# VectorE evacuates TensorE's transposes ahead of its other work in an attention slot, and gathers the old tile's output over two slots

### What does this kernel compute?

```python
# NSA, 8 heads on one key/value head, blocks of 128 queries
p_cmp = masked_softmax(q @ k_cmp - alibi, ...);  o_cmp = p_cmp @ v_cmp      # 63 compressed keys
imp = weighted sums of p_cmp over heads and neighbours
sel = top_k(where(forced, BIG, imp), 8)                                     # 16 blocks of 64 keys
o_slc = softmax(q @ k_slc[sel] - alibi) @ v_slc[sel]
o_win = softmax(q @ k_win[last 512] - alibi) @ v_win[last 512]
o_a = gate0 * o_cmp + gate1 * o_slc + gate2 * o_win
# stick-breaking, 4 heads, all earlier keys;  sliding window of 128 with sinks, 4 heads
o_b = stick_breaking(q_b, k_b, v_b);  o_c = swa_with_sinks(q_c, k_c, v_c, sinks)
y = g0 * (o_a @ w_branch_a) + g1 * (o_b @ w_branch_b) + g2 * (o_c @ w_branch_c)
x = x + g_a * (y @ w_out)
x = x + g_m * grouped_moe(rmsnorm(x) ...)                                   # top 2 of 16 experts
```

### What does the change do?

VectorE's evacuation moves ahead of the normalisation of the compressed probabilities, the selection and the gathers. The gather of the old tile is split: "rest" (bank 7) in slot 1, "slc" (bank 6) in slot 2, ahead of the importance sums. `o_read` now counts five steps a tile, in the order compressed product, window product, rest, selected product, selected sum.

```diff
@@ gather_output @@
-                    dve.wait_ge(o_read, 4 * n + 1)
+                    dve.wait_ge(o_read, 5 * n + 1)
                 elif what == "win" or what == "slc":
-                    i, b = (0, 7) if what == "win" else (1, 6)
+                    i, b, done = (0, 7, 5 * n + 2) if what == "win" else (1, 6, 5 * n + 4)
...
                     dve.tensor_tensor(heads3(part), heads3(psum[:, b, :]), bcast(cf, NSA_H), ALU.mult).then_inc(o_read, 1)
-                    dve.wait_ge(o_read, 4 * n + 2 + i)
-                    own(dve.tensor_tensor(o_tok[:, 0:A_W], o_tok[:, 0:A_W], part, ALU.add))
+                    dve.wait_ge(o_read, done)
+                    total = dve.tensor_tensor(o_tok[:, 0:A_W], o_tok[:, 0:A_W], part, ALU.add)
+                    if what == "win":
+                        own(total)
+                    else:
+                        total.then_inc(o_read, 1)
@@ the slots, VectorE @@
                                       ALU.subtract).then_inc(cmp_in, 1)
+                for t in s["T"]:
+                    evacuate_groups(dve, t, 1)
+                if i == 1 and n:
+                    gather_output(n - 1, "rest")
+                if i == 2 and n:
+                    gather_output(n - 1, "slc")
                 if i == 1 and n < NT:
                     p3 = cmp_p.rearrange("p (h c) -> p h c", h=NSA_H)
...
-                if i == 2 and n:
-                    gather_output(n - 1, "slc")
-                    gather_output(n - 1, "rest")
                 if i == 5 and n < NT:
                     gather_output(n, "cmp")
                 if i == 10 and n < NT:
                     gather_output(n, "win")
-                for t in s["T"]:
-                    evacuate_groups(dve, t, 1)
                 r, w, m = ride(q, 2)
@@ transposes, TensorE @@
                 elif k == "out":
-                    pe.wait_ge(o_read, 4 * n + 4)
+                    pe.wait_ge(o_read, 5 * n + 5)
@@ values, TensorE @@
                 if k == "cmp" and n:
-                    pe.wait_ge(o_read, 4 * n - 1)
+                    pe.wait_ge(o_read, 5 * n - 1)
                 elif k == "win" and n and h == 0:
-                    pe.wait_ge(o_read, 4 * n)
+                    pe.wait_ge(o_read, 5 * n - 2)
                 elif k == "slc" and h == 0:
-                    pe.wait_ge(o_read, 4 * n + 1)
+                    pe.wait_ge(o_read, 5 * n + 1)
                 elif k in ("sb", "swa") and h == 0:
-                    pe.wait_ge(o_read, 4 * n + 2)
+                    pe.wait_ge(o_read, 5 * n + 2)
@@ after the slots, TensorE @@
-            pe.wait_ge(o_read, 4 * NT)
+            pe.wait_ge(o_read, 5 * NT)
```

### What did one profiled run look like?

The page is one execution under the profiler, slowest core; times in us unless marked ns, Lnnn a source line. Parts: engine busy times, 40 slices in busy tenths (PEclk is TensorE's granted clock), DMA queues, the critical chain, the costliest instruction groups (busy, mean ns, idle before and its releaser), DMA issues.

```text
span 1947.3 us, 23447 instructions
## 1 busy us (share of the span) xinstructions
PE 1746.0 (90%) x8509; PEld 1328.5 (68%) x8509; DVE 1005.6 (52%) x1617; ACT 724.0 (37%) x1251; POOL 366.4 (19%) x315
## 2 busy tenths in 40 slices
PE   2999999779898988989989888999965999999997
PEld 1555555667666666767767766788855888888885
DVE  5554422534444454535445447576555464658475
ACT  0421111334343443524435336333230353546364
POOL 3211140000010100101002011000002252526355
PEclk9999999899999988999999998999975999999999
DMA  9434321212211111111111110473352586879695
GB/s 337 152 132 151 87 65 24 67 53 66 65 49 49 49 47 35 49 33 49 49 33 38 44 55 1 149 262 145 126 202 79 184 305 215 301 246 377 198 366 140
DMA packets 146649, 247.13 MB, mean 127 GB/s; under 512 B 6248, under 2 KB 69808, under 8 KB 145232
## 3 DMA queue, kind: packets, MB, share of 16 engines
q1 hardware_dynamic: 138560, 217.82, 33.0%
q0 software_dynamic: 7984, 27.93, 5.9%
HBM read 210.60 MB, written 36.18 MB: 127 GB/s over the span
## 4 chain that ended last, share of the span: by engine, by line
PE 81%; DVE 10%; issue 3%; DMA 3%; ACT 2%; SPq 0%; POOL 0%; DVEq 0%; ACTq 0%; POOLq 0%
PE psum L1704 9%; PE psum L1803 8%; PE psum L1864 8%; PE psum L2018 4%; PE psum L2019 4%; PE psum L2023 4%; PE psum L1832 4%; PE psum L1724 3%; PE psum L1893 3%; PE psum L1896 2%; PE psum L1881 2%; PE psum L1887 2%; PE psum L1882 2%; PE psum L2061 2%; PE psum L1890 2%
## 5 line engine op out<-in xcount | busy, mean ns | idle before, releaser
L1864 PE MATMUL psum<-kv,arena 128*128 128x64 f32 x1464 | 199.7, 281 | 65.2 <-DVE arena L1313 36.8
L1352 DVE TENSOR_REDUCE negm<-psum 128x1 f32<-128x640 f32 (+7 forms) x128 | 90.5, 707 | 295.0 <-PE psum L1805 295.0
L1864 PEld LDWEIGHTS psum<-kv,arena 128*128 128x128 f32 x1464 | 190.2, 202 | 73.3 <-issue 38.6
L755 POOL TENSOR_SCALAR arena<-arena 128x128 f32<-128x128 f32 (+7 forms) x32 | 77.4, 2418 | 799.9 <-ACT arena L982 799.9
L1704 PE MATMUL psum<-arena 128*128 128x512 f32 (+2 forms) x512 | 187.9, 520 | 0.0
L959 ACT ACTIVATE arena<-psum,negm 128x640 f32<-128x640 f32 (+7 forms) x128 | 89.4, 698 | 221.9 <-DVE negm L1352 221.6
L2018 PE MATMUL psum<-heads_r,kv_r 128*128 128x512 f32 x384 | 151.0, 393 | 15.2 <-DVE kv_r L1590 15.2
L1584 DVE TENSOR_TENSOR arena_r<-arena,heads_r 128x2048 fp32r<-128x2048 f32 x64 | 146.7, 2354 | 15.0 <-ACT heads_r L1052 15.0
L1832 PE MATMUL psum<-ident,arena 128*128 128x128 f32 x828 | 133.3, 283 | 23.5 <-ACT arena L959 13.5
L1803 PE MATMUL psum<-kv,heads 112*128 112x512 f32 (+7 forms) x384 | 147.5, 489 | 6.9 <-ACT arena L982 6.4
L2019 PE MATMUL psum<-heads_r,kv_r 128*128 128x512 f32 x384 | 150.8, 393 | 0.0
(11 more groups left out here) (400 smaller groups left out, 3360.8 us busy)
## 6 DMA issues: line engine op xcount, KB each, us to landing
arena<-in_w_exp_gate_dram SPq DMA_DIRECT2D x16, 2048.0 KB, 12.2
arena<-in_w_exp_down_dram SPq DMA_DIRECT2D x16, 2048.0 KB, 12.6
arena<-in_w_exp_up_dram SPq DMA_DIRECT2D x16, 2048.0 KB, 13.8
arena<-in_w_in_dram SPq DMA_DIRECT2D x48, 512.0 KB, 4.1
arena<-in_w_ada_dram SPq DMA_DIRECT2D x7, 2048.0 KB, 15.4
z_dram<-arena SPq DMA_DIRECT2D x48, 256.0 KB, 2.3
arena<-z_dram SPq DMA_DIRECT2D x8, 1536.0 KB, 7.2
bc<-in_w_ada_dram SPq DMA_DIRECT2D x4, 2048.0 KB, 7.8
```

The costliest lines, as they stand in the source:

```text
L1352: dve.tensor_reduce(m1, score_buf(u)[:, 0:w], AX.X, ALU.max, negate=True).then_inc(max_ok, 1)
L1864: mm = pe.matmul(psum[:, bank, c * HD:(c + 1) * HD], pt[:, j * P:(j + 1) * P], v, start=(j == 0), stop=(j == u["nb"] - 1))
```

### How long did it take before?

| what | value |
|---|---|
| time, median of 3 runs | 1945.78 us (1943.41 to 1946.96) |
| profiled execution, own time | 1949.02 us |
| its span | 1947.3 us |
| PE busy | 1746.0 us (90%) |
| DVE busy | 1005.6 us (52%) |
| ACT busy | 724.0 us (37%) |
| POOL busy | 366.4 us (19%) |
| granted TensorE clock, mean | 0.949 |
| chain of waits: PE, DVE, issue | 81%, 10%, 3% |

### What was predicted before the run?

TensorE was taken to bound the attention part, standing still for VectorE at the start of each later tile. The terms 33 + 18 + 8 - 5 = 54 us off 1945.8 gave 1892 us, range 1876 to 1916.

### What happened to the run time?

The edit saved 2.3% of the run time.

The changed kernel takes 1902.52 us (median; 1901.89 to 1903.99) against 1946.37 us for the kernel before beside it: the ratio is 0.9769, 95% interval 0.9757 to 0.9781, so 43.9 us less. The prediction was 1892 us, from 1876 to 1916.

What follows compares the result with a forecast made beforehand.

Steps and rivals of the forecast that it cites:

- The boundary wait: At seven tile boundaries TensorE waits 36.8 us for line 1313, the old tile's last gather copy: 33 us gained.
- The clock behind the wait: After each boundary stall TensorE runs at 0.50 for 5 us, then 0.93 for five: 18 of 20 us gained.
- Evacuation first: VectorE's evacuation ahead of its other work shortens the values' 22.4 us of waits for line 395's copies: perhaps 8 us gained.
- The window gather behind the evacuations in slot 10: Sliding-window values wait for the product of this later gather, 0.6 us in each of eight tiles: 5 us lost.
- The way to the other side: Gather and importance sums fill next slot's start, row maximum late, boundary gains nothing, window gather later: 1958 us; slower 0.04.

### Why direction and size came out as forecast, and which terms were off

The main cause of the 43.9 us is that the window values of a new tile no longer wait for the old tile's output. TensorE stood still 5.3 us at each of seven tile boundaries, because VectorE read bank 7 only in the third slot (slot 2) and last, behind the importance sums and bank 6. Reading it one slot earlier and releasing it by itself took these 36.8 us of waits away. With that half of the change alone (the gather split, VectorE's evacuation left behind its other work) the kernel took 1913.9 and 1914.9 us in two measurements, 32 us less than before; with the other half alone, the evacuation first, it took 1951.4 us, 5 us more.

- **The boundary wait, forecast as 33 of 36.8 us.** It went whole, and about 5.5 us came back one slot later at the first three boundaries (the last point of this list), which leaves 31.3 us. The mechanism is shown by a second dose: with bank 7 read in slot 2 but first, ahead of bank 6 and the importance sums, seven waits of 1.85 to 2.23 us stood there, 13.6 us in all, and the kernel took 1919.6 us. So reading it first in its slot is worth 23 us of waits, and the earlier slot the other 13.6.
- **The clock behind the wait, forecast as 18 us back.** This term was mis-sized, and taken as a gain that comes with the wait. It counted the spells at 0.50 of the clock behind the seven boundary waits and took nearly all of them as saved. They did go, and some short spells elsewhere with them, but others came: in the changed kernel's trace at about 512, 710, 755, 840 and 1094 us, behind waits of 1.1 to 2.1 us, at places where the kernel before ran at full clock, and those at 660 and 1118 us last longer. TensorE's busy time, which with unchanged work moves with the clock, fell by 12.2 us in the execution beside the result; in another execution of the same kernel by 20.3 us. With the gather split alone, where the boundary waits are gone as well, it changed by -0.6 and +6.9 us in the two profiled executions; the granted clock was 0.952 in the mean of ten executions, against 0.950 in 24 of the kernel before and 0.956 in nine of the changed one. So taking the waits away gave back little clock by itself, and that the whole change got two thirds of this term is in part luck. Nor is it a fixed sum: the nine executions of the changed kernel lie between 1896 and 1910 us, and the time goes with the mean granted clock (0.960 to 0.953). The Trainium skill ("TensorE: Matmul & The Clock Gate", Part 1) says that the window of the gate's monitor runs freely and is not reset when a kernel starts, so that the point at which the clock changes varies from run to run. The spread agrees with that in kind.
- **Evacuation first, forecast as 8 us.** The step failed as a source of gain. VectorE's copy did come earlier, and the wait for it fell by 17.1 us (22.4 to 5.3), but the values need ScalarE's copy of the same transposes as well, which stands behind an exponential: the wait for that one rose by 11.7 us (4.8 to 16.5). Of this 6.2 us stand in slot 5 of the four largest tiles, where the values follow their transposes at once and the wait went from 1.69 us for VectorE to 1.54 us for ScalarE; the other 5.5 us have another source (the last point). The two timelines of slot 5, first the kernel before (start, length, engine, line, operation, [idle before and what ended it]):

```profile
1001.62 0.82 DVE L1352 TENSOR_REDUCE negm<-psum 128x1 f32<-128x640 f32 x1 [2.25 <-PE psum L1805]
1002.37 0.68 DVE L1294 TENSOR_TENSOR arena<-psum,gates 128x512 f32<-128x512 f32 x1
...
1003.08 0.69 DVE L395 COPY arena<-psum 128x512 f32<-128x512 f32 x1
...
1003.27 0.27 ACT L393 ACTIVATE arena<-psum 128x128 f32<-128x128 f32 x1
1003.83 1.33 PE L1864 MATMUL psum<-kv,arena 128*128 128x64 f32 x10 [1.69 <-DVE arena L395]
```

  and the changed kernel:

```profile
838.34 0.82 DVE L1356 TENSOR_REDUCE negm<-psum 128x1 f32<-128x640 f32 x1 [2.25 <-PE psum L1810]
839.08 0.68 DVE L395 COPY arena<-psum 128x512 f32<-128x512 f32 x1
839.20 0.79 ACT L959 ACTIVATE arena<-psum,negm 128x640 f32<-128x640 f32 x1 [3.36 <-DVE negm L1356]
...
839.98 0.27 ACT L393 ACTIVATE arena<-psum 128x128 f32<-128x128 f32 x1
840.39 1.73 PE L1869 MATMUL psum<-kv,arena 128*128 128x64 f32 x10 [1.54 <-ACT arena L393]
```

  TensorE is free at 838.85 (840.39 less 1.54). VectorE's copy now ends at 839.76, ScalarE's at 840.25, and the later one sets the start.
- **The window gather behind the evacuations in slot 10, forecast as 5 us back.** The wait for its product is 9.6 us. But it stands largely in place of one that was there: with the gather put ahead again, 7.9 us of waits for VectorE's copies came back, all waits added up to 150.8 us in place of 152.2, and the kernel took 1904.8 us, the same as the change. With this and the point before, evacuating first gives next to nothing in waits: all waits add up to 152.2 and 152.3 us with it and 153.6 and 152.6 us without, where 3 us were forecast (8 less 5).
- **The sum.** Forecast 54 us, measured 43.9; of the waits 36 us were forecast net and 32.7 went, of the clock 18 and 12.2 (in the profiled execution).
- **The way to the other side**, that the old tile's gather and the importance sums would fill the start of the next slot, so that its row maximum came late and the boundary gained nothing. In part this happened, at the first three boundaries, where the slots are short: in the changed kernel the values of slot 3 wait 2.58, 2.10 and 1.54 us there for ScalarE's copy, against less than 0.4 us each in the kernel before and in the one that only evacuates first. The first of them:

```profile
431.37 0.42 DVE L1356 TENSOR_REDUCE negm<-psum 128x1 f32<-128x256 f32 x1
431.71 0.68 DVE L395 COPY arena<-psum 128x512 f32<-128x512 f32 x1
431.83 0.47 ACT L959 ACTIVATE arena<-psum,negm 128x256 f32<-128x256 f32 x1 [2.10 <-DVE negm L1356]
...
432.29 0.37 ACT L393 ACTIVATE arena<-psum 128x256 f32<-128x256 f32 x1
...
432.72 0.66 PE L1869 MATMUL psum<-kv,arena 128*128 128x64 f32 x4 [2.58 <-ACT arena L393]
```

  The scores of slot 3 are written at 429.07, but VectorE has bank 6 and the importance sums until 431.33, so its row maximum, the exponential and ScalarE's copy behind it all come 2.3 us late. At the four later boundaries little of this is left: at one of them the row maximum starts 0.50 us behind the start of the slot's transposes (944.70 and 944.20), against 0.20 before (986.99 and 986.79), and a wait for ScalarE's copy in that slot rose from 0.80 to 1.09 us.

What stays open: on one chip the whole change took 1907.9 us and the split without evacuation first 1914.9 us, with the same waits. The 7 us go with the granted clock (0.953 to 0.960 against 0.947 to 0.958), and at equal clock the two kernels are within 3 us. Evacuating first alone had the lowest clock of all (0.945 to 0.947 in ten executions, 0.948 to 0.953 in the kernel before), so it is not that order by itself. Why the two together get the higher clock more often no run here shows.

### What carries over to other kernels?

Where the engine that bounds a stage stands still at every tile for the last of a row of reads from one buffer, release that buffer by itself, and read it ahead of work that is needed later; that is worth the wait. Then look at what the moved reads push back in the next step: here they made a row maximum late in the short slots, for 5.5 us. Moving one of two engines' evacuations ahead helps only until the other's becomes the last: look at both before counting the wait as gained. And count the clock behind a removed wait as a range that reaches down to nothing, since low spells stood behind other, shorter waits once the long ones were gone.

### What did the runs show of the hardware?

The granted clock fell to half behind waits as short as 1.1 to 2.1 us, yet not behind every wait of that size: the kernel before waited 1.69 us, until 1003.83, and ran on at 1.00. It did so behind all four waits of 1.69 us in slot 5, while with the gather split alone three of the same four waits of 1.69 us were followed by spells at half clock. The same kernel, with the same waits (152.2 and 152.3 us), had a TensorE busy time of 1733.8 us in one execution and 1725.7 us in another, and 8 us more or less of span with it. In the kernel before, four of the gate projection's matmuls with 512 columns took 2.05 us where PEclk was 0.50 and 1.17 us at 1.00. The Trainium skill ("TensorE: Matmul & The Clock Gate", Part 1) names 1.2 and 2.4 GHz as the gate's two levels. The trace agrees in kind: the ratio of these two times is 1.75, somewhat under the two of the levels.
